# A mixer's attention loop: new places for the sliding-window units among the window and selected-block units

### What does this kernel compute?

```python
# NSA: 8 heads, one key/value head; three partial outputs per head
o_a = gb[..., 0:1] * o_cmp + gb[..., 1:2] * o_slc + gb[..., 2:3] * o_win
#   o_cmp: softmax over 64 compressed keys; its weights also choose 8 blocks of 64 keys
#   o_slc: softmax over the chosen blocks;  o_win: softmax over the last 512 keys
o_b = stick_breaking(qkv_b[:, :, 0], qkv_b[:, :, 1], qkv_b[:, :, 2])   # 4 heads, all earlier keys
o_c = swa_with_sinks(...)                                             # 4 heads, last 128 keys, sinks
g = jax.nn.sigmoid(merge).reshape(B, S, N_BRANCH, D)
y = g[:, :, 0] * (o_a @ w_branch_a) + g[:, :, 1] * (o_b @ w_branch_b) + g[:, :, 2] * (o_c @ w_branch_c)
return y @ w_out
```

### What does the change do?

The order of the units in a tile changes. Before, the four swa units stood in slots 6, 9, 12 and 15, where the rides are: win 0 to 5, swa 0, win 6 and 7, swa 1, slc 0 and 1, swa 2, slc 2 and 3, swa 3, slc 4 to 7. After, it is win 0 to 7, slc 0, swa 0, slc 1 and 2, swa 1, slc 3 and 4, swa 2, slc 5 and 6, swa 3, slc 7, so that swa stands in slots 9, 12, 15 and 18. The rides stay in slots 6, 9, 12 and 15. With it the banks of the value products trade places (slc from 7 to 6, swa and sb from 6 to 7), and the semaphore counts follow: slc 0 now waits for the gather of cmp, and swa 0 and sb 0 for the gather of win. DVE gathers win in slot 10 instead of 11, and of the tile before it gathers the swa and sb part ("rest") in slot 1 and slc in slot 2, instead of the other way round.

```diff
--- before.py
+++ after.py
@@ -265,16 +265,17 @@
 
 
 
-        RIDE_SLOTS = (6, 9, 12, 15)
         units, slots = [], []
         for n in range(NT):
             lo = max(0, n - NSA_WINDOW // P)
-            order = [("win", h, lo) for h in range(NSA_H)] + [("slc", h, 0) for h in range(NSA_H)]
-            for h, i in enumerate(RIDE_SLOTS):
-                order.insert(i, ("swa", h, max(0, n - 1)))
+            order = [("win", h, lo) for h in range(NSA_H)]
+            for h in range(NSA_H):
+                order.append(("slc", h, 0))
+                if h % 2 == 0:
+                    order.append(("swa", h // 2, max(0, n - 1)))
             for i, (kind, h, lo) in enumerate(order):
                 slots.append(dict(n=n, i=i, unit=dict(kind=kind, h=h, n=n, lo=lo), ride=None, extra=[]))
-            for h, i in enumerate(RIDE_SLOTS):
+            for h, i in enumerate((6, 9, 12, 15)):
                 slots[-len(order) + i]["ride"] = dict(kind="sb", h=h, n=n, lo=0)
         per_tile = len(order)
         for i in range(6):
@@ -1294,12 +1295,12 @@
                                       ALU.mult).then_inc(o_read, 1)
                     dve.wait_ge(o_read, 5 * n + 1)
                 elif what == "win" or what == "slc":
-                    i, done = (0, 5 * n + 2) if what == "win" else (1, 5 * n + 3)
+                    i, b, done = (0, 7, 5 * n + 2) if what == "win" else (1, 6, 5 * n + 4)
                     dve.wait_ge(pv_done, last_v[(what, n)] + 1)
                     cf = coef[:, i * NSA_H:(i + 1) * NSA_H]
                     own(dve.reciprocal(cf, den[:, n % 2, i * NSA_H:(i + 1) * NSA_H]))
                     own(dve.tensor_tensor(cf, cf, gate4[:, n, 2 - i, :], ALU.mult))
-                    dve.tensor_tensor(heads3(part), heads3(psum[:, 7, :]), bcast(cf, NSA_H), ALU.mult).then_inc(o_read, 1)
+                    dve.tensor_tensor(heads3(part), heads3(psum[:, b, :]), bcast(cf, NSA_H), ALU.mult).then_inc(o_read, 1)
                     dve.wait_ge(o_read, done)
                     total = dve.tensor_tensor(o_tok[:, 0:A_W], o_tok[:, 0:A_W], part, ALU.add)
                     if what == "win":
@@ -1311,9 +1312,9 @@
                     cf = coef[:, 2 * NSA_H:]
                     own(dve.tensor_tensor(cf, den[:, n % 2, 2 * NSA_H:], sink_e[:, :], ALU.add))
                     own(dve.reciprocal(cf, cf))
-                    own(dve.tensor_tensor(heads3(o_tok[:, A_W + B_W:]), heads3(psum[:, 6, 0:C_W]), bcast(cf, SWA_H),
+                    own(dve.tensor_tensor(heads3(o_tok[:, A_W + B_W:]), heads3(psum[:, 7, 0:C_W]), bcast(cf, SWA_H),
                                           ALU.mult))
-                    dve.tensor_copy(o_tok[:, A_W:A_W + B_W], psum[:, 6, C_W:]).then_inc(o_read, 1)
+                    dve.tensor_copy(o_tok[:, A_W:A_W + B_W], psum[:, 7, C_W:]).then_inc(o_read, 1)
 
             def out_lo(n):
                 dve.wait_ge(o_hi_ok, n + 1)
@@ -1366,9 +1367,9 @@
                 for t in s["T"]:
                     evacuate_groups(dve, t, 1)
                 if i == 1 and n:
+                    gather_output(n - 1, "rest")
+                if i == 2 and n:
                     gather_output(n - 1, "slc")
-                if i == 2 and n:
-                    gather_output(n - 1, "rest")
                 if i == 1 and n < NT:
                     p3 = cmp_p.rearrange("p (h c) -> p h c", h=NSA_H)
                     dve.wait_ge(cmp_e, n + 1)
@@ -1395,7 +1396,7 @@
                                       ALU.mult).then_inc(sel_ok, 1)
                 if i == 5 and n < NT:
                     gather_output(n, "cmp")
-                if i == 11 and n < NT:
+                if i == 10 and n < NT:
                     gather_output(n, "win")
                 r, w, m = ride(q, 2)
                 if r:
@@ -1843,20 +1844,20 @@
                 pt = probT[u["v"] % 2]
 
                 if k == "cmp" and n:
-                    pe.wait_ge(o_read, 5 * n)
+                    pe.wait_ge(o_read, 5 * n - 1)
                 elif k == "win" and n and h == 0:
                     pe.wait_ge(o_read, 5 * n - 2)
                 elif k == "slc" and h == 0:
+                    pe.wait_ge(o_read, 5 * n + 1)
+                elif k in ("sb", "swa") and h == 0:
                     pe.wait_ge(o_read, 5 * n + 2)
-                elif k in ("sb", "swa") and h == 0:
-                    pe.wait_ge(o_read, 5 * n + 1)
                 if k == "cmp":
                     for g in range(NSA_H // 2):
                         mm = pe.matmul(psum[:, 6, g * P:(g + 1) * P], pt[:, g * P:(g + 1) * P], v_cmp[:, :],
                                        start=True, stop=True)
                     mm.then_inc(pv_done, 1)
                     return
-                bank, c = {"win": (7, h), "slc": (7, h), "swa": (6, h), "sb": (6, SWA_H + h)}[k]
+                bank, c = {"win": (7, h), "slc": (6, h), "swa": (7, h), "sb": (7, SWA_H + h)}[k]
                 for j in range(u["nb"]):
                     t = u["lo"] + j
                     if k in ("win", "slc"):
```

### What did one profiled run look like?

How to read it: one execution, slowest core, us unless ns; L and a number is a source line. 1 busy time by engine, 2 the same in 40 slices (tenths; PEclk the granted TensorE clock), 3 DMA queues, 4 the chain that set the end, 5 groups by cost and what they waited for, 6 DMA issues and landing times. The chain is left out here.

```text
span 1846.9 us, 23443 instructions
## 1 busy us (share of the span) xinstructions
PE 1710.7 (93%) x8509; PEld 1304.6 (71%) x8509; DVE 1004.6 (54%) x1617; ACT 719.9 (39%) x1251; POOL 366.8 (20%) x315
## 2 busy tenths in 40 slices
PE   1999999799999899999999988999947999999996
PEld 1555464577877687877878667878846888888885
DVE  5564432436555555455554465775554656567485
ACT  0321110344454534445354453341131545446373
POOL 3221141000010101011020110000012253536355
PEclk9999999899999899999999989999958999999998
DMA  9343251132222111111111202743263788879694
GB/s 335 138 163 134 91 115 25 41 86 69 69 60 62 51 35 52 52 52 53 35 52 35 75 1 92 284 171 137 92 216 95 253 270 271 270 270 330 217 369 135
DMA packets 146649, 247.13 MB, mean 134 GB/s; under 512 B 6248, under 2 KB 69808, under 8 KB 145232
## 3 DMA queue, kind: packets, MB, share of 16 engines
q1 hardware_dynamic: 138560, 217.82, 34.7%
q0 software_dynamic: 7984, 27.93, 6.3%
HBM read 210.60 MB, written 36.18 MB: 134 GB/s over the span
## 5 line engine op out<-in xcount | busy, mean ns | idle before, releaser
L754 POOL TENSOR_SCALAR arena<-arena 128x128 f32<-128x128 f32 (+7 forms) x32 | 77.4, 2419 | 694.9 <-ACT arena L981 694.9
L1868 PE MATMUL psum<-kv,arena 128*128 128x64 f32 x1464 | 189.1, 272 | 1.6 <-ACT arena L392 1.6
L1708 PE MATMUL psum<-arena 128*128 128x512 f32 (+2 forms) x512 | 189.0, 523 | 0.0
L1868 PEld LDWEIGHTS psum<-kv,arena 128*128 128x128 f32 x1464 | 184.2, 196 | 4.0 <-ACT arena L392 2.1
L1355 DVE TENSOR_REDUCE negm<-psum 128x1 f32<-128x640 f32 (+7 forms) x128 | 90.4, 706 | 160.2 <-PE psum L1809 160.1
L2025 PE MATMUL psum<-heads_r,kv_r 128*128 128x512 f32 x384 | 150.8, 393 | 15.2 <-DVE kv_r L1594 15.2
L1807 PE MATMUL psum<-kv,heads 112*128 112x512 f32 (+7 forms) x384 | 147.6, 489 | 12.1 <-ACT arena L981 9.8
L958 ACT ACTIVATE arena<-psum,negm 128x640 f32<-128x640 f32 (+7 forms) x128 | 89.4, 698 | 176.1 <-DVE negm L1355 175.9
L1588 DVE TENSOR_TENSOR arena_r<-arena,heads_r 128x2048 fp32r<-128x2048 f32 x64 | 146.7, 2353 | 15.0 <-ACT heads_r L1051 15.0
L2026 PE MATMUL psum<-heads_r,kv_r 128*128 128x512 f32 x384 | 150.6, 392 | 0.0
L1708 PEld LDWEIGHTS psum<-arena 128*128 128x128 f32 x512 | 95.9, 192 | 76.8 <-issue 73.9
(11 more groups left out here) (400 smaller groups left out, 3343.7 us busy)
## 6 DMA issues: line engine op xcount, KB each, us to landing
arena<-in_w_exp_gate_dram SPq DMA_DIRECT2D x16, 2048.0 KB, 11.7
arena<-in_w_exp_down_dram SPq DMA_DIRECT2D x16, 2048.0 KB, 12.4
arena<-in_w_exp_up_dram SPq DMA_DIRECT2D x16, 2048.0 KB, 13.9
arena<-in_w_in_dram SPq DMA_DIRECT2D x48, 512.0 KB, 4.1
arena<-in_w_ada_dram SPq DMA_DIRECT2D x7, 2048.0 KB, 14.9
z_dram<-arena SPq DMA_DIRECT2D x48, 256.0 KB, 2.3
arena<-z_dram SPq DMA_DIRECT2D x8, 1536.0 KB, 7.1
bc<-in_w_ada_dram SPq DMA_DIRECT2D x4, 2048.0 KB, 7.9
```

What stands on the lines that cost most here:

```text
L1708: mm = pe.matmul(psum[:, 4 + s % 3, 0:w], hT[:, k, n * P:(n + 1) * P], slot(slot_of(L_TOK + ch))[:, k, 0:w], start=(k == 0), stop=(k == NK ...
L1868: mm = pe.matmul(psum[:, bank, c * HD:(c + 1) * HD], pt[:, j * P:(j + 1) * P], v, start=(j == 0), stop=(j == u["nb"] - 1))
```

### How fast was the old version?

| | before |
|---|---|
| median of 3 runs | 1850.15 us (1848.62 to 1854.67) |
| the profiled execution's own time | 1848.62 us |
| its span in the trace | 1846.9 us |
| PE busy | 1710.7 us (93%) |
| DVE busy | 1004.6 us (54%) |
| ACT busy | 719.9 us (39%) |
| POOL busy | 366.8 us (20%) |

### Did it help?

Run time went up by 1.2%.

The kernel after takes 1876.21 us (median of 4 runs, 1869.43 to 1878.59) against 1850.11 us before: 1.0121 times the time, 95% interval 1.0099 to 1.0144. That is 26 us slower by the two medians, and 18 to 27 us by the interval, whose ratio is not the quotient of these medians.

A forecast was written before the change was run, and what follows sets the result against it. The prediction took TensorE to bound the kernel (busy 99.83 of 100 us in the sixth tile's stretch) and summed +6.6 + 2.2 - 3 to about +6 us: 1856 us, 8 in 10 between 1848 and 1863.

The forecast's parts named there:

- Direction: Whole kernel: slower by about 6 us; chances slower 0.49, within 0.3% 0.37, faster 0.14.
- The gather wait: Slot 10, tiles 4 to 7: swa 0's value product waits for the window gather, 1.4 us in each tile.
- The wait of slot 6: Tiles 4 to 7: the ride's scores wait for maximum and exponential, mostly covered by transposes and values, about 0.8 us each.
- Tiles 4 to 6 lose 6.6 us: Both new TensorE waits together, 2.2 us per tile, paid in full in three tiles: 6.6 us.
- The last tile: Tile 7: pays 2.2 us of new waits, gets some 3 us of old idle time back.
- the 3 us expected: Last tile: up to 1.9 us off the longest copy wait, final gathers about 1 us shorter.
- The strongest way to the other side: Window gather done before TensorE asks, half of the last tile's 12.7 us waits removed: about 1844 us; faster had 0.14.

### Why was the prediction wrong: right waits, one of them sized at a third, and their price in clock left out?

**The main cause.** The kernel works through eight query tiles (0 to 7) of 20 slots, one attention head to a slot, and a stick-breaking head rides along in slot 6. The change puts two waits on TensorE, the engine that bounds the loop, in tiles 4 to 7. The scores of the ride in slot 6 wait 2.0 to 2.6 us for the exponential of window head 6 (win 6), which holds the same two banks, and the values of the first sliding-window head (swa 0) wait 0.8 to 1.8 us in slot 10 for the window gather. Together they are 9.9 + 5.9 us. Four of the six waits in tiles 4 to 6 are followed by a stretch at half clock, which loses another 13.6 us there (the sum of one minus the granted clock over time; before it was 0). With the gather moved one slot earlier and the slot 6 wait filled with idle matmuls the kernel took 1852.1 us, against 1876.2 us for the change and 1850.1 us before.

**Direction and the two waits: right.** The prediction named these two waits, the tiles 4 to 7 for both, and said that each is paid in full because TensorE had no idle time there. Exchanging win 6 and swa 0 alone in the kernel before, which makes the slot 6 wait and not the other, cost 16.6 us (1866.9 us); moving the window gather alone one slot earlier in the changed kernel gave back 14.5 us (1861.7 us).

**The gather wait, 1.4 us each: the size held.** It measured 1.81, 1.70, 1.59 and 0.83 us in tiles 4 to 7.

**The wait of slot 6, 0.8 us each: a failed estimate.** It measured 2.62, 2.01, 2.62 and 2.62 us. The prediction let TensorE's transposes and values cover most of the latency of maximum and exponential. But there are no values left in slot 6: the list of slot 5 ends with the transpose of the block selection, a unit without values, and the code multiplies any waiting values before such a unit. In the timeline of the changed kernel the values of win 4 stand at 700.18 us, ahead of the selection's transpose at 701.24; in that of the kernel before they stand at 698.52, ahead of 699.58. Their 1.2 us were counted as cover and were already spent, which is most of the 1.7 us that the estimate missed on average; no run takes the rest apart. Nor does the slot's share of the gate projection cover the wait: its eight matmuls, 2.1 us in tile 4 of the kernel before, come behind the ride's scores. No run puts them ahead.

**Tiles 4 to 6 lose 6.6 us: the failed term.** They lost 23.9 us. The waits there are 12.4 us, 5.8 more than the term, 4.9 of it by the estimate above. The other half is the clock, which the prediction did not price at all: it took a wait to cost its own length. (The waits and the 13.6 us of lost clock add up to 2.1 us more than the tiles lost, so the split is approximate.) Behind the 2.62 us wait of tile 4 the granted clock was 0.50, and a batch of four 512-column matmuls took 1.91 us instead of 1.08. Ten idle matmuls in the slot 6 wait of each tile, which make nothing ready earlier, kept the clock behind it at 1.00 and made the kernel 14.3 us faster (1861.9 us): a rival that lays the slow stretch to a backlog of other engines falls with that. On the page "TensorE: Matmul & The Clock Gate" of the Trainium skill, Part 1 tells of the two clock levels, and "HAM oscillation — how this bites in real kernels" of waits between batches of matmuls that each leave the next batch at the low clock. The trace agrees on the levels, with 0.50 or 0.51 over 4 us behind four of the six waits and 1.00 ahead of them, but not on every wait having it; and where the page draws its waits at 3 to 5 us, waits of 1.7 to 2.6 us were enough here. The last tile of the kernel before, with its waits and a granted clock of 0.86 from 1070 to 1140 us, was a row that could have warned.

**The last tile: the net held, partly by luck.** The prediction had it 0.8 us shorter, its own new waits counted; it came out 1.3 us shorter (97.2 to 96.0 us). Its new waits were 3.5 us instead of 2.2, and what the old waits gave back was more than the 3 us expected: the wait behind the stick-breaking copies fell by 3.1 us and that before the output transposes by 1.2 us. The two misses offset each other.

**The strongest way to the other side** (VectorE has the gather done before it is needed, and the last tile's waits halve, 1844 us): its first condition failed, as the gather came 0.8 to 1.8 us late.

**What stays open.** Which wait is followed by half clock: the slot 6 wait of 2.0 us in tile 5 was followed by it in the changed kernel and was not with the gather moved. So how much the moved gather gives back by itself stays open too: of the 15.0 us between these two profiled executions, 3.4 us are that stretch, and 3.3 us arose before the moved gather had run at all.

### What carries over to other kernels?

Where TensorE is busy all the time at full clock, price a new wait at more than its length: here 12.4 us of waits in three tiles cost 23.9 us, as half clock followed most of them. Before counting other work as cover for a wait, find that work in the timeline, in the engine's real order, as a branch of the program may have moved it ahead. When a slower kernel shows more busy time for the same number of matmuls, look at the granted clock by stretches before looking for more work.

### What did the runs show of the hardware?

A wait of 1.6 to 2.6 us in a TensorE stream that is otherwise full was often enough for a stretch at half clock (granted clock 0.50 behind the 2.62 us of tile 4). It did not always come. In the changed kernel the gather wait of tile 5 (1.70 us) had it, and those of tiles 4 and 6 (1.81 and 1.59 us) had not; with idle matmuls in slot 6 the same waits of tiles 5 and 6 were followed by a lower clock (0.69 and 0.74 over 4 us), and that of tile 4 was not. The stretch behind the slot 6 wait lost 3.4 us of clock time in each of tiles 4 to 6 of the changed kernel, and 1.7 us each with the exchange of win 6 and swa 0 alone, behind waits of the same length. Matmuls whose result nobody reads, in place of idling, kept the full clock: 1.00 behind slot 6 of tiles 4 to 7.
